# A hybrid attention layer: B's scores and the projection blocks move in pairs of moves

### What does this kernel compute?

```python
h = rms_norm(x, g_pre) * (1 + scale) + shift            # scale, shift, gate from c @ w_ada
qa, ka, va, ga, qb, kb, vb, gb = split(h @ w_in)
# A: 8 query heads, 2 key heads of 64; every query sees all 2048 keys
oa = softmax(rope(rms(qa)) @ rope(rms(ka)).T / 8) @ va * silu(ga)
# B: 8 query heads, 2 key heads; a block of 128 queries sees 384 keys
s = qb @ kb.T / 8 + bias[rel]                           # masked to a window of +-128
m = max(max(s), sink)
ob = (exp(s - m) / (sum(exp(s - m)) + exp(sink - m))) @ vb * silu(gb)
out = x + gate * rms_norm(concat(oa, ob) @ w_out, g_post)
```

### What does the change do?

B's scores of two heads, in the two row halves of TensorE, are computed in every even move, into banks 7 and 6, behind A's value products. VectorE reduces both in the odd move. The pieces of other work are done whole, in odd moves only, in bank 6, and wait for the first of the two reductions. B's exponentials go two moves behind A's (one move later than before), in the order of the reductions; VectorE's sum and reciprocal of B follow later by a move as well. The core of the diff:

```diff
         def place(m, job):
             feats.append(job)
-            work[m].append(job + (0,))
-            work[m + 1].append(job + (1,))
+            work[m].append(job)
...
             else:
                 for k in range(2):
                     if 2 * (G - 1) + k < len(others):
-                        place(m0 + 2 * k, others[2 * (G - 1) + k])
+                        place(m0 + 2 * k + 1, others[2 * (G - 1) + k])
...
-            place(m0 + 4, ("ga", G // 4, G % 4))
+            place(m0 + 5, ("ga", G // 4, G % 4))
...
+        ORD = (2, 0, 3, 1)
...
                     pe_a_qk(e, 2 * m + 2)
                     pe_a_qk(e, 2 * m + 3)
-                pe_b_qk(e, m // 8, m % 8)
                 pe_a_pv(e, 2 * m)
                 pe_a_pv(e, 2 * m + 1)
-                for k, a, b, part in work[m]:
+                if m % 2 == 0:
+                    pe_b_qk(e, m // 2)
+                for k, a, b in work[m]:
+                    e.wait_ge(s_ttr, m)
...
-        def pe_feat(e, k, j, nt, part):
+        def pe_feat(e, k, j, nt):
...
-            if part == 0:
-                pe_wait_bank6(e, (k, j, nt))
-            for kc in range(4 * part, 4 * part + 4):
+            for kc in range(KC):
...
-        def pe_b_qk(e, n, h):
-            j, parts = 2 * (h // 4) + h % 2, (lo, hi)[(h // 2) % 2]
+        def pe_b_qk(e, q):
+            n, j = q // 4, q % 4
...
-                e.wait_ge(s_ttr, 8 * n + h)
-            if h == 0 and n % 4 == 0 and n >= 4:
+                e.wait_ge(s_ttr, 2 * q)
+                for job in work[2 * q - 1]:
+                    pe_wait_evac(e, job)
+            if j == 0 and n % 4 == 0 and n >= 4:
                 e.wait_ge(s_fev, number[("qb", 3, n // 4)] + 1)
-            e.matmul(bank(7)[:, 0:128 * (c1 - c0)], QB[parts, j, qsl], KB[parts, ksl], start=True, stop=True).then_inc(s_bqk, 1)
+            for b, parts in ((7, lo), (6, hi)):
+                e.matmul(bank(b)[:, 0:128 * (c1 - c0)], QB[parts, j, qsl], KB[parts, ksl], start=True, stop=True).then_inc(s_bqk, 1)
...
-                if 1 <= m <= nM:
-                    act_b_exp(e, (m - 1) // 8, (m - 1) % 8)
+                if m >= 2:
+                    act_b_exp(e, m - 2)
...
-        def act_b_exp(e, n, h):
+        def act_b_exp(e, p):
+            n, hb = p // 8, p % 8 // 4
+            h = 4 * hb + ORD[p % 4]
...
             for m in range(nM + 5):
                 G, k8 = m // 8, m % 8
-                if m < nM:
-                    dve_b_scores(e, G, k8)
+                if m < nM and m % 2 == 1:
+                    dve_b_scores(e, m // 2)
+                if m >= 6 and m % 4 == 2:
+                    dve_b_den(e, (m - 6) // 8, (m - 6) % 8 // 4)
...
-                if m >= 2 and m - 2 < nM and (m - 2) % 4 == 3:
-                    dve_b_den(e, (m - 2) // 8, ((m - 2) % 8) // 4)
...
-            e.tensor_tensor_reduce(out=s4[hb][:, h % 4, jsl], in0=bank(7)[:, 0:128 * (c1 - c0)], in1=BT[:, h, jsl], scale=-0.125,
-                                   scalar=nsink[:, h:h + 1], op0=ALU.add, op1=ALU.min, accum_out=nm[:, 8 * n + h:8 * n + h + 1]).then_inc(s_ttr, 1)
+            for b, h in ((6, 4 * hb + 2 + jj), (7, 4 * hb + jj)):
+                e.tensor_tensor_reduce(out=s4[hb][:, h % 4, jsl], in0=bank(b)[:, 0:128 * (c1 - c0)], in1=BT[:, h, jsl], scale=-0.125,
+                                       scalar=nsink[:, h:h + 1], op0=ALU.add, op1=ALU.min, accum_out=nm[:, 8 * n + h:8 * n + h + 1]).then_inc(s_ttr, 1)
```

More of the change, by code:

```diff
@@ L292, in build_program @@
             if G == 0:
-                place(m0, ("gb", 0, 0))
-                place(m0 + 2, ("gb", 1, 0))
+                place(m0 + 1, ("gb", 0, 0))
+                place(m0 + 3, ("gb", 1, 0))
             else:
@@ L297, in build_program @@
                     if 2 * (G - 1) + k < len(others):
-                        place(m0 + 2 * k, others[2 * (G - 1) + k])
+                        place(m0 + 2 * k + 1, others[2 * (G - 1) + k])
             if G == 13:
-                work[m0 + 2].append(("g1", 0, 0, 0))
-                work[m0 + 3].append(("g2", 0, 0, 0))
+                work[m0 + 3].append(("g1", 0, 0))
             if G == 14:
-                work[m0].append(("g1", 1, 0, 0))
-                work[m0 + 1].append(("g2", 1, 0, 0))
-            place(m0 + 4, ("ga", G // 4, G % 4))
+                work[m0 + 1].append(("g2", 0, 0))
+                work[m0 + 3].append(("g1", 1, 0))
+            if G == 15:
+                work[m0 + 1].append(("g2", 1, 0))
+            place(m0 + 5, ("ga", G // 4, G % 4))
             if G == 0:
-                place(m0 + 6, ("gb", 2, 0))
+                place(m0 + 7, ("gb", 2, 0))
             else:
-                work[m0 + 7].append(("bpv", G - 1, 0, 0))
+                work[m0 + 7].append(("bpv", G - 1, 0))
         number = {job: k for k, job in enumerate(feats)}
@@ L312, in build_program @@
         gate_number = {job: k for k, job in enumerate(gates)}
-        in_bank6 = [w[0:3] for ws in work for w in ws if w[3] == 0] + [("bpv", NT - 1, 0)]
-        order6 = {job: k for k, job in enumerate(in_bank6)}
+        ORD = (2, 0, 3, 1)
         def keys(n):
@@ L531, in pe_program @@
                     else:
-                        pe_feat(e, k, a, b, part)
+                        pe_feat(e, k, a, b)
             for ch in range(8):
@@ L537, in pe_program @@
                 if tb == 3:
+                    pe_wait_evac(e, ("bpv", NT - 2, 0))
+                    e.wait_ge(s_ttr, nM)
                     pe_b_pv(e, NT - 1)
@@ L642, in pe_a_pv, with pe_wait_evac @@
             e.matmul(bank(OB2, hi), ones_bf, pt[:, 1, :], start=st, stop=sp_).then_inc(s_pv, 1)
[L644 to L649, removed]
+        def pe_wait_evac(e, job):
+            kind, a, b = job
             if kind == "bpv":
@@ L663, in pe_feat @@
                 slot = SLOT_GB[j]
-                if nt == 0 and part == 0:
+                if nt == 0:
                     e.wait_ge(d_slot[slot], 16)
@@ L667, in pe_feat @@
                 slot = SLOT_GA[j]
-                if nt == 0 and part == 0:
+                if nt == 0:
                     e.wait_ge(d_slot[slot], 32 if j == 3 else 16)
-            if part == 0:
-                pe_wait_bank6(e, (k, j, nt))
-            for kc in range(4 * part, 4 * part + 4):
+            for kc in range(KC):
                 mm = e.matmul(bank(6), wslot[slot][:, kc, :], hT[:, kc, nt * 512:(nt + 1) * 512], start=(kc == 0), stop=(kc == KC - 1))
-            if part == 1:
-                mm.then_inc(s_f, 1)
+            mm.then_inc(s_f, 1)
         def pe_gate(e, n):
             e.wait_ge(d_wgate, 16 * (n + 1))
-            pe_wait_bank6(e, ("g1", n, 0))
             for kc in range(KC):
@@ L684, in pe_gate_bcast @@
         def pe_gate_bcast(e, n):
-            pe_wait_bank6(e, ("g2", n, 0))
             e.wait_ge(s_gr, 2 * n + 2)
             e.matmul(bank(6), ones_f[0:1, :], grow[:, n * 512:(n + 1) * 512], start=True, stop=True).then_inc(s_g2, 1)
-        def pe_b_qk(e, n, h):
-            j, parts = 2 * (h // 4) + h % 2, (lo, hi)[(h // 2) % 2]
+        def pe_b_qk(e, q):
+            n, j = q // 4, q % 4
             c0, c1 = keys(n)
@@ L693, in pe_b_qk @@
             qsl = slice(128 * n, 128 * (n + 1))
-            if n == 0 and h == 0:
+            if q == 0:
                 e.wait_ge(s_pfe, NP)
                 e.wait_ge(s_vev, 8)
+                e.wait_ge(s_rln, 12)
             else:
-                e.wait_ge(s_ttr, 8 * n + h)
-            if h == 0 and n % 4 == 0 and n >= 4:
+                e.wait_ge(s_ttr, 2 * q)
+                for job in work[2 * q - 1]:
+                    pe_wait_evac(e, job)
+            if j == 0 and n % 4 == 0 and n >= 4:
                 e.wait_ge(s_fev, number[("qb", 3, n // 4)] + 1)
-            e.matmul(bank(7)[:, 0:128 * (c1 - c0)], QB[parts, j, qsl], KB[parts, ksl], start=True, stop=True).then_inc(s_bqk, 1)
+            for b, parts in ((7, lo), (6, hi)):
+                e.matmul(bank(b)[:, 0:128 * (c1 - c0)], QB[parts, j, qsl], KB[parts, ksl], start=True, stop=True).then_inc(s_bqk, 1)
         def pe_b_pv(e, n):
@@ L705, in pe_b_pv @@
             pt = PTB[n % 2].rearrange("p (g u j c) q -> p g u j c q", g=2, u=2, j=2)
-            pe_wait_bank6(e, ("bpv", n, 0))
             for hb in range(2):
@@ L762, in act_program @@
                     act_a_exp(e, 2 * m + 1)
-                if 1 <= m <= nM:
-                    act_b_exp(e, (m - 1) // 8, (m - 1) % 8)
-                for k, a, b, part in (work[m - 2] if m >= 2 else ()):
-                    if k in ("ga", "gb") and part == 1:
+                if m >= 2:
+                    act_b_exp(e, m - 2)
+                for k, a, b in (work[m - 2] if m >= 2 else ()):
+                    if k in ("ga", "gb"):
                         act_tanh(e, k, a, b)
@@ L836, in act_tanh @@
             e.activation(out=etmp[g % 2], in_=xg[g % 2], func=AF.Tanh, scale=0.5).then_inc(s_tanh, 1)
-        def act_b_exp(e, n, h):
```

(47 more changed lines are left out.)

### What does the profiler show before the change?

The page is one execution under the profiler, slowest core; times in us unless marked ns, Lnnn a source line. Parts: engine busy times, 40 slices in busy tenths (PEclk is TensorE's granted clock), DMA queues, the critical chain, the costliest instruction groups (busy, mean ns, idle before and its releaser), DMA issues.

```text
span 577.0 us, 10591 instructions; the slowest of 8 cores (569.5 to 577.0 us)
## 1 busy us (share of the span) xinstructions
PE 478.9 (83%) x3014; PEld 191.6 (33%) x3014; DVE 379.5 (66%) x716; ACT 416.9 (72%) x736; POOL 165.2 (29%) x118
## 2 busy tenths in 40 slices
PE   0146499789899999898999898999898988878994
PEld 0032165344333333333333333333333323233441
DVE  0444467773047767878777878776887776666765
ACT  1301666244599999999999999999999889932442
POOL 1510897456002123123213212312321332310000
PEclk9986889899899999999999999999999999998998
DMA  7899768524501221211411211231225546857885
GB/s 117 195 155 227 169 200 192 169 84 79 102 1 29 55 29 29 56 28 28 75 28 29 55 28 29 41 45 28 48 36 103 100 65 110 85 147 277 287 298 212
DMA packets 71579, 58.69 MB, mean 102 GB/s; under 512 B 55122, under 2 KB 61026, under 8 KB 70756
## 3 DMA queue, kind: packets, MB, share of 16 engines
q1 hardware_dynamic: 60772, 36.42, 25.1%
q0 software_dynamic: 10752, 21.60, 21.2%
HBM read 48.12 MB, written 10.50 MB: 102 GB/s over the span
## 4 chain that ended last, share of the span: by engine, by line
PE 39%; DMA 17%; ACT 14%; issue 13%; DVE 8%; POOL 6%; SPq 1%; POOLq 0%; ACTq 0%; DVEq 0%
PE psum L673 9%; ACT big L829 9%; PE psum L725 8%; PE psum L625 6%; PE psum L639 5%; DMA big<-x 5%; DMA scr<-row 4%; DMA big<-w_ada 4%; PE psum L641 4%; DMA big<-big 4%; ACT big L843 3%; PE psum L607 2%; DVE big L1044 2%; DVE big L996 2%; PE psum L701 2%
## 5 line engine op out<-in xcount | busy, mean ns | idle before, releaser
L829 ACT ACTIVATE big<-psum 128x1024 bf16<-128x1024 f32 x256 | 248.2, 1027 | 12.1 <-PE psum L626 9.2
L473 POOL TENSOR_TENSOR big<-big 128x1536 bf16<-128x1536 f32 (+1 forms) x32 | 84.7, 2648 | 238.8 <-DVE big L1058 238.8
L1044 DVE CUSTOM_DVE_ANT_0 big<-psum,big 128x384 f32<-128x384 f32 (+1 forms) x128 | 75.2, 588 | 50.0 <-PE psum L701 48.5
L639 PE MATMUL psum<-big 128*64 128x512 bf16 x256 | 100.3, 392 | 4.9 <-DVE big L990 2.8
L625 PE MATMUL psum<-big 64*128 64x512 bf16 x256 | 84.3, 379 | 21.7 <-ACT big L829 20.8
L640 PE MATMUL psum<-big 128*64 128x512 bf16 x256 | 100.6, 393 | 0.0
L642 PE MATMUL psum<-big 128*64 128x512 bf16 x256 | 97.5, 381 | 0.0
L641 PE MATMUL psum<-big 128*64 128x512 bf16 x256 | 97.5, 381 | 0.0
L673 PE MATMUL psum<-big 128*128 128x512 bf16 x352 | 92.0, 384 | 0.0
L626 PE MATMUL psum<-big 64*128 64x512 bf16 x256 | 85.3, 383 | 0.0
L843 ACT ACTIVATE big<-big 128x384 f32<-128x384 f32 (+1 forms) x128 | 78.2, 611 | 6.4 <-DVE big L1044 6.0
(11 more groups left out here) (115 smaller groups left out, 671.3 us busy)
## 6 DMA issues: line engine op xcount, KB each, us to landing
big<-x SPq DMA_DIRECT2D x24, 512.0 KB, 5.9
out<-big SPq DMA_DIRECT2D x16, 512.0 KB, 3.3
big<-w_ada POOLq DMA_DIRECT2D x6, 1024.0 KB, 11.7
big<-x POOLq DMA_DIRECT2D x8, 512.0 KB, 9.7
big<-w_col POOLq DMA_DIRECT2D x13, 256.0 KB, 9.8
big<-big SPq DMA_DIRECT2D x80, 32.0 KB, 3.4
scr<-row POOLq DMA_DIRECT2D x1, 2048.0 KB, 24.5
big<-w_out POOLq DMA_DIRECT2D x8, 256.0 KB, 5.9
```

The source lines that it names most:

```text
L473: e.tensor_tensor(out=P4[hb][:, :, jsl], in0=s4[hb][:, :, jsl], in1=den[:, i0:i0 + 4].unsqueeze(2).broadcast_to([128, 4, 128 * (c1 - c0)]) ...
L639: e.matmul(bank(OB1, lo), V[:, kb, 0:64], pt[:, 0, :], start=st, stop=sp_)
L829: e.activation(out=PT[i % 4], in_=psum[:, sL:sL + 2, :], func=AF.Exp, scale=0.125).then_inc(s_exp, 1)
L1044: e.tensor_tensor_reduce(out=s4[hb][:, h % 4, jsl], in0=bank(7)[:, 0:128 * (c1 - c0)], in1=BT[:, h, jsl], scale=-0.125, scalar=nsink[:, h: ...
```

### How long did it take before?

| what | value |
|---|---|
| median of 3 executions | 581.2 us (578.59 to 596.19) |
| the profiled execution's own time | 578.55 us |
| its span on the slowest core (core 2) | 577.0 us |
| TensorE matmul busy | 478.9 us (83%) |
| ScalarE busy | 416.9 us (72%) |
| VectorE busy | 379.5 us (66%) |
| A's exponential (L829), 128x1024 | 256 of mean 1027 ns |
| B's exponential (L843), 128x384 | 128 of mean 611 ns |
| B's score reduction on VectorE (L1044) | 128 of mean 588 ns |
| projection blocks, one matmul (L673) | 352 of mean 384 ns |
| reciprocal on VectorE (L996) | 64 of mean 944 ns |
| gate product on VectorE (L1021) | 32 of mean 1120 ns |

### What was predicted before the run?

ScalarE was taken to set the sweep's pace, busy 48.16 of 50 us. Up to 11.8 us of recovered waits (about 569 us) would nearly cancel against added waits: 580 us, 8 in 10 between 569 and 593.

### Did it help?

The kernel now needs 3.2% more time.

The changed kernel took 599.0 us (median of 4 executions) beside 581.1 us before: a ratio of 1.032, 95% interval 1.028 to 1.036. It is 17.9 us slower. In some executions the cores of a die show a lower granted clock than the others and the time is longer (616.9 us once here); the ratios leave these out, and for the kernel with blocks in two pieces one execution of six remains. The profiled execution took 598.2 us, with a span of 596.6 us on its slowest core.

What follows compares the result with a forecast made beforehand.

Steps and rivals of the forecast that it cites:

- The step that failed: Sweep: a whole block keeps TensorE from A's next scores for 1.9 us, returning part of 11.8 us as waits.
- the ceiling of the gain: ScalarE's waits in the sweep, 6.0 us for B's reduced scores and 5.8 for A's scores: together 11.8, about 569 us.
- the two to cancel nearly: Sweep: recovered ScalarE waits against waits added by whole blocks and the VectorE-TensorE loop, leaving 580 us.
- The gain: Sweep: shifting B's exponentials by one move should remove their 6.0 us of waiting for VectorE's scores.
- The loop through the shared bank: Bank 6, VectorE and TensorE: 16.7 us busy plus 3.9 and 0.6 gives 21.2 us per eight moves, today's period.
- The way to slower that was named: Sweep: uneven VectorE work makes a block wait about 1 us per group, 16 groups, 596 us; slower by over 2%: 0.25.

### Why was the prediction wrong?

- **The main cause.** The change issues a projection block as eight matmuls in a row, where the kernel before issued four in each of two moves with A's next scores between them. ScalarE, whose exponentials of A set the pace, has only two steps of A's scores in store. From the last scores of a move to the first of the next, TensorE now has the value products (1.1 us) and a whole block (1.9 us) to do; ScalarE has 2.5 us of work in that time and then stands idle, 0.84 us in one pair of moves read in the timeline. A's exponentials waited 35.9 us for A's scores, with 5.8 before, and 40 of the 43 waits stand right behind a block. Issuing the blocks in one piece in the kernel before, with nothing else changed, took 602.9 us beside 582.1, a loss (3.6%) as large as that of the whole change (3.2%). So whole blocks are enough to make the loss; dividing them again in the changed kernel did not by itself undo it, and there the shared bank stands in the way (below).
- **The step that failed.** The prediction named the mechanism ("a whole block also keeps TensorE from A's next scores for 1.9 us at a stretch") and sized it as "part of the 11.8 us comes back as waits": part of the 6.0 and 5.8 us that ScalarE had waited before, which were the ceiling of the gain. It expected the two to cancel nearly. The wait was 35.9 us, three times that ceiling; 20.0 us of it stand behind blocks that had waited for no reduction and were only long, which alone is more than the 11.8. The term was compared with the idle time that was there before, though a new wait has no such bound. The prediction's own numbers gave its size: a whole block puts 1.9 - 1.04 = 0.86 us more between two feeds of ScalarE, and 44 blocks make up to some 38 us (an estimate from the time of four matmuls in the kernel before).
- **The gain was read rightly, and given back.** B's exponentials were expected to lose their 6.0 us of waiting for VectorE; 0.7 us was left. ScalarE stood idle more all the same: busy 44.87 of 50 us, with 48.16 before. TensorE's busy time fell from 478.9 to 473.6 us with B's scores in pairs. What this and the later exponentials of B bought is hidden: the whole change is 0.4% quicker than the undivided blocks alone, with intervals that overlap, but that is after the cost of the shared bank.
- **The loop through the shared bank.** Bank 6 holds scores of B and, in the next move, a block; so a block waits for VectorE's reduction of the scores, and VectorE, in its program order, for the block. This loop was predicted to be as long as the period of before, so that it would cost nothing yet. The trace shows a cost: nine blocks waited 8.7 us for reductions, and 14.4 of the 35.9 us that A's exponentials waited stand behind these nine. With VectorE's reciprocals cut from 128 columns to one, the blocks' wait went and the kernel gained 8.3 us, but the kernel before gained 5.3 us from the same cut, and the difference, some 3 us, isn't clear of noise; what the loop cost in all is not settled. It matters more as an obstacle: with the blocks divided again but the bank still shared, TensorE waited 32.3 us for reductions and the time was 608.4 us; with the reciprocals cut as well, 582.5 us, still 1.5% above the kernel before with that cut. The two costs don't add up: dividing the blocks paid (1.0%) only once the reciprocals were cut. What makes the 1.5% that is left is not shown; TensorE still waited 10.6 us for reductions and 18.5 us for copies of A's output there.
- **The way to slower that was named** had nearly the right time (596 us), by luck: its cause was the lesser one, uneven work on VectorE that makes a block wait 1 us in each of 16 groups. Those waits were 9, and 8.7 us in all.
- **What stays open:** what the pairing and the late exponentials are worth without a shared bank. No bank was free to try it. The Trainium skill (TensorEngine Tiling (Array Packing), Gotcha 1: PSUM Pressure) says that row tiles write to different PSUM banks; in the changed kernel the two heads go to banks 7 and 6 and run side by side (0.34 us for both, where one took 0.32 before), and no run here put both into one.

### What carries over to other kernels?

Where one engine feeds the pacing engine and also has filler work, the filler's longest unbroken piece must fit into what the pacing engine has in store: count its work from one feed to the next, and compare the two sums, not the busy shares. Here 5.3 us less work on TensorE, with ScalarE setting the pace, went along with 17.9 us more time, and a wait newly made was not bounded by the idle time that was there. Sharing a buffer between two kinds of work joins their cycles: look at what else stands in program order between the read that frees it and the next write, before the pieces are merged or split.

### What did the runs show of the hardware?

A tiny addition on VectorE can be held until a product on GpSimd ends. In the kernel after, the four-column addition (L1048) that follows the reductions (GpSimd's product and VectorE's timeline):

```profile
301.87 2.75 POOL L472 TENSOR_TENSOR big<-big 128x1536 bf16<-128x1536 f32 x1 [9.13 <-DVE big L1057]
...
302.86 0.61 DVE L1043 CUSTOM_DVE_ANT_0 big<-psum,big 128x384 f32<-128x384 f32 x1
...
303.59 1.04 DVE L1048 TENSOR_TENSOR big<-big 128x4 f32<-128x4 f32 x1
```

The addition starts at 303.59 and ends at 304.63, the product ends at 304.62; the reduction, which reads PSUM and SBUF, takes its usual 0.61 us beside the same product. A like addition without a product beside it took 0.15 us. The Trainium skill (SBUF — State Buffer, Who interferes with whom) says that a VectorE instruction with two SBUF inputs contends with a GpSimd one that reads SBUF, that contention on the port pair they share is an exclusive lock, and that the order of issue decides who blocks. The trace agrees: the addition, issued later, ends when the product ends, to 0.01 us. The mean of this addition rose from 384 to 970 ns with the change, while the gate product's (two SBUF inputs too) fell from 1120 to 708 ns: the collision moved from one to the other. In the kernel before, a gate product (L1021) that starts at 236.82 us, inside a GpSimd product that runs from 236.52 to 239.27, takes 2.99 us; with no product beside it it takes 0.63.
